# A streaming-encoder layer on eight cores: tile 7's load moved ahead of the bias, and the work of the set-up steps dealt out anew

**Profiler page.** How to read it: one execution, slowest core, us unless ns; L and a number is a source line. 1 busy time by engine, 2 the same in 40 slices (tenths; PEclk the granted TensorE clock), 3 DMA queues, 4 the chain that set the end, 5 groups by cost and what they waited for, 6 DMA issues and landing times.

```text
span 666.7 us, 17599 instructions; the slowest of 8 cores (658.2 to 666.7 us)
## 1 busy us (share of the span) xinstructions
PE 619.6 (93%) x5980; PEld 349.8 (52%) x5980; DVE 467.2 (70%) x624; ACT 368.0 (55%) x666; POOL 215.0 (32%) x261
## 2 busy tenths in 40 slices
PE   5679879887899889999999999999999999999997
PEld 2224635553455445555555555555555555555553
DVE  2565338687476757777777777777777777777775
ACT  0225557576255645555555556666666666665563
POOL 3025343175423323333333333233332323223220
PEclk9989999999999989999999999999999999999999
DMA  8999998273655335665465655555744556334352
GB/s 228 313 207 254 188 245 274 82 204 107 163 128 127 70 91 135 128 136 135 128 137 135 136 135 136 130 135 134 136 135 136 135 136 135 104 105 103 105 120 95
DMA packets 94622, 97.81 MB, mean 147 GB/s; under 512 B 74820, under 2 KB 75332, under 8 KB 94408
## 3 DMA queue, kind: packets, MB, share of 16 engines
q1 hardware_dynamic: 88920, 76.23, 47.0%
q0 software_dynamic: 5616, 20.45, 10.9%
HBM read 67.69 MB, written 16.78 MB: 127 GB/s over the span
## 4 chain that ended last, share of the span: by engine, by line
PE 73%; DMA 13%; DVE 4%; issue 4%; SPq 2%; ACT 2%; POOL 1%; DVEq 0%; ACTq 0%; POOLq 0%
PE bank L507 30%; PE bank L660 14%; PE bank L523 7%; PE Sc L514 6%; PE O L634 5%; DMA sb_Wb<-w_in 3%; DMA sb_xt<-xo 3%; DMA sb_shared<-w_ada 3%; PE Sc L606 3%; PE bank L606 2%; DMA sb_hT<-sb_hb 2%; PE bank L707 2%; DMA sb_shared<-w_uT 2%; DVE sb_shared L1232 1%; PE bank L560 1%
## 5 line engine op out<-in xcount | busy, mean ns | idle before, releaser
L507 PE MATMUL bank<-sb_Wb,sb_hT 128*128 128x512 bf16 x1104 | 264.3, 384 | 13.8 <-DMA sb_hT<-sb_hb 4.6
L507 PEld LDWEIGHTS bank<-sb_Wb,sb_hT 128*128 128x128 bf16 x1104 | 102.2, 99 | 129.7 <-issue 23.1
L1042 ACT ACTIVATE sb_shared<-sb_shared 128x1024 bf16<-128x1024 f32 x96 | 102.8, 1071 | 66.1 <-DVE sb_shared L1232 65.9
L660 PE MATMUL bank<-sb_Wob,sb_late 128*128 128x512 bf16 x496 | 113.2, 379 | 2.1 <-POOL sb_Wob L1499 1.3
L1476 POOL TENSOR_TENSOR sb_rq<-sb_ssq,sb_mhalf 128x8 f32<-128x8 f32 x32 | 58.2, 1818 | 173.8 <-DVE sb_ssq L1181 173.8
L1218 DVE SCALAR_TENSOR_TENSOR sb_shared<-sb_shared,bank 128x512 f32<-128x512 f32 x64 | 44.0, 687 | 49.8 <-ACT sb_shared L1017 49.8
L660 PEld LDWEIGHTS bank<-sb_Wob,sb_late 128*128 128x128 bf16 x496 | 45.8, 98 | 55.6 <-issue 2.9
L1482 POOL TENSOR_TENSOR sb_rq<-sb_ssq,sb_mhalf 128x8 f32<-128x8 f32 x36 | 60.7, 1686 | 19.9 <-DVE sb_ssq L1187 18.7
L1266 DVE TENSOR_TENSOR sb_xr<-bank,sb_xr 128x512 f32<-128x512 f32 x64 | 44.2, 690 | 31.6 <-PE bank L660 26.9
L1039 ACT ACTIVATE sb_shared<-Sc,sb_bcol 128x256 bf16<-128x256 f32 x152 | 59.7, 483 | 7.3 <-PE Sc L606 6.2
L523 PEld LDWEIGHTS bank<-sb_hT,sb_Wb 128*128 128x128 bf16 x1024 | 59.4, 98 | 6.2
(11 more groups left out here) (108 smaller groups left out, 755.5 us busy)
## 6 DMA issues: line engine op xcount, KB each, us to landing
sb_xt<-xo SPq DMA_DIRECT2D x32, 512.0 KB, 5.4
sb_xr<-xo SPq DMA_DIRECT2D x32, 512.0 KB, 5.9
out<-sb_xr POOLq DMA_DIRECT2D x29, 512.0 KB, 6.8
sb_shared<-w_ada SPq DMA_DIRECT2D x17, 512.0 KB, 11.3
sb_Wb<-w_in POOLq DMA_DIRECT2D x10, 512.0 KB, 13.5
sb_xt<-xh SPq DMA_DIRECT2D x4, 512.0 KB, 14.8
sb_shared<-w_uT SPq DMA_DIRECT2D x4, 512.0 KB, 9.4
sb_Wob<-w_ada SPq DMA_DIRECT2D x4, 512.0 KB, 18.1
```

The source lines that it names most:

```text
L507: m = pe.matmul(bank[b][:, :], lhsT=hT_of(j)[:, kc, :], rhs=Wb[:, n, kc, :], start=(kc == 0), stop=(kc == 7))
L660: m = pe.matmul(bank[b][:, :], lhsT=yT[j % NYT][:, kc * 128:(kc + 1) * 128], rhs=Wob[:, kc, n * 512:(n + 1) * 512], start=(kc == 0), stop= ...
L1042: act.activation(out=p_of(j, u), in_=sbb[(biased(j, u) - 1) % 2], func=AF.Exp).then_inc(S["p_set"], 1)
```

**Old kernel.**

- time, median of 3 runs: 664.11 us (663.2 to 670.29)
- the profiled execution: its time, its span: 668.27 us, 666.7 us
- spans of cores 0 to 7: 658.6, 663.7, 662.1, 666.7, 658.2, 663.4, 664.5, 658.8 us
- core 3: PE, VectorE, ScalarE, GpSimd busy: 93%, 70%, 55%, 32%
- core 3, 78 to 101 us: PE busy, DMA share: 18.71 of 23.00 us, 1.02
- core 3, 64 to 78 us and 78 to 101 us: bytes moved: 185 GB/s, 255 GB/s
- core 3, 141 to 177 us: PE busy: 15.62 of 21.00 us and 12.51 of 15.00 us
- core 3, 240 to 400 us: PE busy: 159.45 of 160.00 us
- PE's wait ahead of tile 6's h transposes (its line 490, ended by ScalarE's line 989), cores 0, 2, 3, 4, 6: 5.3, 4.6, 3.1, 5.4, 3.8 us
- PE's longest wait for a transposed h by DMA, cores 2, 3, 6: 1.8, 4.1, 1.3 us

**Task.**

```python
def rms_norm(x, g):
    xf = x.astype(jnp.float32)
    y = xf * lax.rsqrt(jnp.mean(xf * xf, axis=-1, keepdims=True) + EPS)
    return (y * g.astype(jnp.float32)).astype(x.dtype)

mod = c @ w_ada[l] + b_ada[l]                     # c (4,1024), w_ada (1024,3072)
shift, scale, gate = jnp.split(mod, 3, axis=-1)
h = rms_norm(x, norm_g[l]) * (1.0 + scale[:, None, :]) + shift[:, None, :]
proj = h @ w_in[l]                                # x (4,8192,1024), w_in (1024,3072)
q, k = rms_norm per head of 64 (8 heads); v, u (512 each), z (1024)
a_out = chunk_attention(q, k, v, rel_bias[l])     # chunks of 64, own and 8 to the left,
                                                  # softmax(q k / 8 + bias), times v
p_out = multiscale_pool(u, w_pool[l], pool_scale[l])  # trailing means over 2, 4, 8, 16, minus u
y = jnp.concatenate([a_out, p_out], axis=-1) * jax.nn.silu(z)
x = x + gate[:, None, :] * (y @ w_out[l])
```

**Patch.** Tile 7's x is loaded right behind tile 6's, before SyncE waits for the query weights and loads the attention's bias. In step 5, tile 5's u projection comes behind two `pv`, and in all set-up steps ScalarE copies u before it squares the x of tile s + 2. The eight gate sums and the eight folds stand at other places (`SUMS`, `FOLDS`; fold 5 moves to step 7 on GpSimd, fold 6 to step 7 on VectorE). Tile 4's two outputs are made in the middle of step 8, with tile 5's left at its end. Tile 8's pool output moves to bank 0 with `conv_bank`, and the y of tiles 7 and 8 is transposed in bank 2 in place of bank 0. In steps 11 to 35 the h of the next tile is shifted on VectorE right after `sum_q`, and its DMA transpose is issued first.

```diff
+SUMS = {(NHALO + 1, 8): (0,), (NHALO + 2, 0): (1, 2), (NHALO + 2, 2): (3,), (NHALO + 2, 6): (4, 5), (NHALO + 3, 0): (6,), (NHALO + 3, 2): (7,)}
+FOLDS = {(NHALO + 3, 6): (0,), (NHALO + 3, 7): (2, 4), (NHALO + 3, 8): (6,)}
...
         def conv_bank(j):
+            if j == OUT1:
+                return 0
...
+        def y_bank(j):
+            return 2 if by_dma(j + 2) else BYT
...
             load_x(5)
             load_x(6)
+            load_x(7)
             sp.wait_ge(S["q_in0"], 16)
...
                 sp.dma_start(out=dst[:], in_=src).then_inc(S["band_in"], 16)
-            load_x(7)
             load_x(8)
...
             for s in range(STEADY, LAST + 2):
+                if s + 1 < NT:
+                    turn_h(s + 1)
                 if s < NT:
                     turn_q(s)
+                    turn_k(s)
                 if s - 2 < LAST - 1:
                     turn_y(s - 2)
-                if s < NT:
-                    turn_k(s)
-                if s + 1 < NT:
-                    turn_h(s + 1)
...
@@ PE, step 5 @@
             pv(b, 0)
-            proj(a, 3, at("u", a), "u_mm", "u_set", nu(a))
             scores(b, 2)
             pv(b, 1)
+            proj(a, 3, at("u", a), "u_mm", "u_set", nu(a))
...
@@ PE, steps 8 to 10 @@
-                if len(outs) == 1:
-                    outp(outs[0], 0)
+                outp(outs[0], 0)
...
-                if len(outs) == 1:
-                    outp(outs[0], 1)
+                outp(outs[0], 1)
...
                 pv(b, 3)
                 if len(outs) == 2:
-                    outp(outs[0], 0)
-                    outp(outs[0], 1)
+                    outp(outs[1], 0)
                 proj_zT(a, z_bank(a, 1))
                 if len(outs) == 2:
-                    outp(outs[1], 0)
                     outp(outs[1], 1)
...
@@ ScalarE, set-up steps @@
                 copy_v(a)
+                copy_u(a)
                 if s + 2 < NT:
                     stats(s + 2)
-                copy_u(a)
...
@@ VectorE @@
             def set_up(s, k):
-                if s == NHALO + 1 and 6 <= k < 9:
-                    gate_sum(k - 6)
-                if s == NHALO + 2 and k in (0, 7, 8):
-                    gate_sum((3, 4, 5)[(0, 7, 8).index(k)])
-                if s == NHALO + 3 and k in (0, 2):
-                    gate_sum(6 + k // 2)
-                if s == NHALO + 3 and 6 <= k < 9:
+                for kc in SUMS.get((s, k), ()):
+                    gate_sum(kc)
+                for kc in FOLDS.get((s, k), ()):
                     dve.wait_ge(S["gate_set"], 2)
-                    fold_gate(2 * (k - 6))
-                if s == OUT1 and k == 7:
-                    fold_gate(6)
+                    fold_gate(kc)
...
                 set_up(s, 6)
-                if s == NHALO + 2:
-                    gate_z(b, 1)
-                    y_pool(b)
-                if len(outs) == 1:
+                if outs:
                     residual(outs[0], 0)
...
                     add_bias(b, 4)
-                if len(outs) == 1:
+                if s == NHALO + 2:
+                    gate_z(b, 1)
+                    y_pool(b)
+                if outs:
                     residual(outs[0], 1)
                 set_up(s, 7)
                 gate_z(gated(s)[-1], 0)
-                if len(outs) == 2:
-                    for j in outs:
-                        residual(j, 0)
-                        residual(j, 1)
+                for j in outs[1:]:
+                    residual(j, 0)
+                    residual(j, 1)
...
@@ VectorE, steps 11 to 35 @@
                 sum_q(a)
+                if nxt is not None:
+                    shift_h(nxt)
                 sum_k(a)
...
                 y_scaled(c)
-                if nxt is not None:
-                    shift_h(nxt)
...
@@ GpSimd, step 7 and step 8 @@
                     fold_gate(3)
+                    fold_gate(5)
                 if s == OUT1 and k == 2:
-                    fold_gate(5)
                     fold_gate(7)
```

More of the change, by code:

```diff
@@ L639, in turn_y @@
                 pe.wait_ge(S["yatt_set"], no(j))
-                take(BYT)
+                b = y_bank(j)
+                take(b)
                 for kc in range(4):
-                    t = pe.transpose(out=bank_bf[BYT][:, kc * 128:(kc + 1) * 128], in_=yb[j % 2][:, kc * 128:(kc + 1) * 128], identity=ident[:])
+                    t = pe.transpose(out=bank_bf[b][:, kc * 128:(kc + 1) * 128], in_=yb[j % 2][:, kc * 128:(kc + 1) * 128], identity=ident[:])
                 t.then_inc(S["y_turned"], 1)
-                held[BYT] = ("yT_set", no(j))
+                held[b] = ("yT_set", no(j))
             def outp(j, n):
@@ L1047, in copy_yT @@
                     act.wait_ge(S["out_mm"], 2 * (no(j) - NYT))
-                act.activation(out=yT[j % NYT][:, 0:512], in_=bank_bf[BYT][:, 0:512], func=AF.Copy).then_inc(S["yT_set"], 1)
+                act.activation(out=yT[j % NYT][:, 0:512], in_=bank_bf[y_bank(j)][:, 0:512], func=AF.Copy).then_inc(S["yT_set"], 1)
             def copy_yT_last(j):
```

**Predicted.** The prediction took TensorE to bound the kernel, with gains only in its waits before 240 us: 1.2 + 1.8 + 3.8 = 6.8 us, so 657.3 us, with a range of 652 to 662.5 us.

**Effect.** New time over old: 0.9889, so faster.

The kernel after takes 655.55 us (median of 4 runs, 654.99 to 663.17) against 664.03 us (median of 4, 663.2 to 670.29): the ratio is 0.9889 with a 95% interval of 0.9841 to 0.9936, 1.1% or some 7.4 us (4.2 to 10.6 by the interval; the medians differ by 8.5). The profiled executions differ by more, 668.27 and 655.51 us, as that of before was a long one.

A forecast was written before the change was run, and what follows sets the result against it.

The forecast's parts named there:

- The term for step 5: Step 5: removing the wait for tile 7's x, less the cost of the earlier load, gains net 1.2 us.
- The wait for tile 7's x: Step 5: ScalarE waits 5.49 us, TensorE loses 3.09 us at tile 6's transposes; removal gains about 3.5 us on slower cores.
- the charge: Before step 5: loading 512 KB ahead of the query weights, at 185 to 255 GB/s, costs 2.3 us.
- clock cost for step 12: Step 12, core 3: eight matmuls after the wait take 3.28 us instead of 1.89; perhaps 1 us of clock.
- The term for the dealing out: Steps 5 to 8: waits removed in steps 7 and 8, an added fold's cost and moved gate sums gain net 1.8 us.
- The wait for GpSimd's fold: Steps 7 and 8: TensorE's 1.33 us wait for this fold should go.
- The additional fold ahead of the z gating: Step 7: VectorE's extra fold precedes the z gating, already awaited for 1.70 us, and loses about 1.5 us.
- The 1.01 us ahead of tile 8's pooling: Steps 7 and 8: TensorE's 1.01 us wait for tile 5's residual should go, as outputs fill waits in step 8.
- The term for steps 11 to 35: Step 12: turning h first removes the slow cores' wait and its clock cost, taken as a gain of 3.8 us.
- step 12's wait for the transposed h: Step 12: 4.08 us on core 3; removal gains 5.5 us there, 1.3 to 1.8 us of wait on cores 6 and 2.
- can gain nothing from another order: Steady steps: TensorE is busy 159.45 of 160.00 us from 240 to 400 us, so reordering gains nothing there.

**Why the prediction came near, and which of its terms were mis-sized.**

The forecast of 657.3 us was 1.8 us above the measured 655.55. It gave 1.2 us to step 5, 1.8 us to the dealing out in steps 5 to 8 and 3.8 us to the steady steps; the gain came from the first two alone.

**Main cause: TensorE waits less in the set-up steps 5 to 10, by two changes that bring more together than each alone.** With steps 11 to 35 left as before and all else changed, the kernel took 656.89 us (ratio 0.9878, 8.1 us). One change is the early load: on the profiled cores the stretch from step 5's first scores to tile 4's transposed z projection fell from 17.6 to 22.0 us to 14.5 us each. The other is the dealing out of sums, folds, outputs and banks: from tile 4's z to tile 11's it took 125.6 us on the mean of the cores before and 121.4 us with both changes. The early load alone had a ratio of 0.9981 (1.3 us), the dealing out alone 0.9944 (3.7 us), the order of u alone 0.9999. So the early load is worth 1.3 us by itself and 4.4 us behind the dealing out (an estimate, the difference of 8.1 and 3.7, which were measured on two chips, each against the kernel before). The mean span of the cores, which varies less than that of the slowest, says the same: the load takes off 0.9 us, the dealing out 3.9, both together, with the order of u, 7.6.

**The term for step 5 was mis-sized: 1.2 us, against 4.4 behind the dealing out.** That the load alone gave 1.3 us does not bear it out, as both of its parts were off. The wait for tile 7's x was taken as some 3.5 us and 2.3 us were charged for 512 KB moved ahead of the query weights. The runs do not show the charge: step 5 began at 81.2 to 83.4 us on the mean of the cores in the four kernels profiled with the late load, and at 82.5 to 83.7 us in five of the six with the early one. The sixth, the early load with the gate sums moved, began it at 85.8 us; two of its cores ran at a clock of 0.953, but the others began at 85.2 us on the mean, and why stays open. The wait, 1.9 to 5.4 us on the eight cores, cost more than itself, as the granted clock fell behind it: on core 3 it was 0.50 over 100 to 102 us, and eight matmuls took 2.40 us instead of 1.89 (3.57 us in the kernel with the order of u alone changed). The prediction counted this clock cost for step 12 and not for step 5. What it missed on the other side is a second wait under the first: VectorE's first gate sum stands in front of tile 4's last bias and waits for its own DMA. With the early load alone this wait was 1.7 to 4.7 us, TensorE lost up to 3.4 us behind it, and the stretch from tile 4's z to tile 9's was 91.7 us on the mean, against 89.5 in a kernel that differs from before only in steps 11 to 35. So of the 4.2 us that step 5 gave against that kernel (19.3 to 15.1), 2.2 were lost again. Putting only the gate sums back into the kernel after brought that wait back, at 1.3 us on the mean of the cores and 3.7 us on the worst, without a difference in the time that could be told.

**The term for the dealing out was 1.8 us, and 3.7 were measured (interval 0.9 to 6.6 us, which holds both).** The direction was right, several items were not, and the traces tell which; no run changed the folds, the outputs or the banks alone. The wait for GpSimd's fold was to go: it was 1.3 us on three of the eight cores before and is 1.3 to 1.7 us on all eight after. The additional fold ahead of the z gating was to cost 1.5 us: from the scores before to the scores behind these two projections of step 7 it took 6.64 us on core 3 before, and 7.53 us on core 3 and 8.04 on core 0 after, so it cost 0.9 to 1.4 us; on core 0 nearly all of that is clock, as seven matmuls took 2.47 us and eight 2.40, where the same trace has 1.67 and 1.89 at the full clock. The 1.01 us ahead of tile 8's pooling did go. Not counted were two waits of 0.98 and 0.97 us for the bias of the scores in step 8, which tile 4's outputs now fill, and two of 0.84 and 0.89 us in steps 9 and 10, where the v projection needed the bank that ScalarE had not yet emptied of the transposed y: with y in another bank, tile 9's z to tile 10's fell from 19.28 to 18.23 us on every core. The prediction had no term for the banks.

**The term for steps 11 to 35 was the one that failed: 3.8 us forecast, none found.** Removing step 12's wait for the transposed h was right: the distance from tile 11's to tile 12's z went from up to 22.9 us to 17.0 on every core. The step that failed was to credit this to the time with nothing set against it, on the sentence that the steady steps "can gain nothing from another order"; they can lose. With h shifted early the power for the query norm on GpSimd runs beside VectorE's shift and takes 2.44 us instead of 1.66; the key norm is late, TensorE waits for it (0.20 to 0.32 us in four steps), and five steps are 0.1 to 0.4 us longer on every core. Tile 12's z to tile 35's takes 392.5 us on nearly all cores, where a core without single long steps took 390.9, and 0.6 us more are lost between tiles 9 and 11 (35.3 us against 34.7 with these steps put back). So every core pays some 2 us. What is saved is on some cores alone, whose single long steps go (a wait of 2.1 us for the transposed h made one step 3.9 us longer): with these steps put back in the kernel after, the fastest core took 647.6 us and the slowest 655.4 on the mean of the runs, against 650.3 and 655.8 in the kernel after. Changed alone, they gave a ratio of 0.9985; put back in the kernel after, 0.9878 against 0.9889. The wait at step 12 was also less in other executions: the profiled one of before was, at 668.27 us, 4.2 us above the median, and with steps 11 to 35 put back in the kernel after no core lost more than 0.35 us there. The prediction took the wait of one execution's slowest cores as the price of every execution.

**The total** came near by luck in part, because two terms too small and one too large nearly cancelled: 4.4 + 3.7 + 0 = 8.1 us against 1.2 + 1.8 + 3.8 = 6.8 us (the 4.4 is what the 3.7 leave of the measured 8.1, so the first sum holds by construction).

**What to carry to other kernels.**

When a load is late, look who stands behind the instruction that waits, on every engine that waits in a fixed order: here x held ScalarE, and a gate sum's DMA held VectorE under the same shadow, so that removing one wait showed the next, and the load paid only with the work behind it dealt out anew. Price such a wait with the clock behind it, and read it on all cores and not on the slowest of one execution. An instruction moved into an idle place of one engine may slow another engine's work beside it; ask what runs on GpSimd at that moment. Where engines share a few banks, ask of each result how long it holds its bank and who wants it next.

**What the runs showed of the hardware.**

The same power of 128 x 8 values on GpSimd took 1,662 ns by itself and 2,442 ns when it ran beside VectorE's sum of two SBUF tensors of 128 x 1024. VectorE's folds, products of two SBUF tensors, took 1.23 us by themselves and 2.54 and 3.06 us in step 7 of the kernel before (core 3), where GpSimd folds too; GpSimd's own folds beside them took 2.37 and 2.35 us, as without company. The Trainium skill, "GPSIMD Engine Reference", Specifications, says that GpSimd shares its SBUF interfaces with VectorE and contends with instructions that have two SBUF inputs; the traces agree, and the size of it here is 0.78 us on a power of 1.66 us.

A transpose of h by DMA landed 3.2 us after its issue at the median in the kernel before (core 3), but 6.8 us in the worst case, and 3.1 and 5.0 us in the kernel after on the same core, where it is issued ahead of the other transposes and of the two loads of 512 KB.
